# Moving weight splits to GpSimd, the centre tap to VectorE, and reordering transposes and row loads in a two-block transformer kernel

## What was changed

- The low parts of the context and of the k and v weights are computed by GpSimd instead of VectorE; q's stay on VectorE. ScalarE makes the context's high parts after the first head's silu instead of before the first head.
- The centre tap of the convolution, until now a scaled ScalarE copy from PSUM that began the sum, becomes a ninth tap on VectorE, whose first tap is a plain multiply.
- TensorE makes all ten column transposes and the 8x10 end factors first, and then the Fourier sums; the one-column sums (`mid`) follow all of the DFT instead of alternating with its second half. VectorE's copies follow the same order.
- The first k head starts with the context product (part 2), as the other k heads do.
- After the experts the rows are loaded in parts of 2, 3 and 3 tiles instead of 1, 3 and 4, and behind the loads of ak and av instead of ahead of them in the queue. A small Sqrt of ScalarE ahead of the row statistics is gone.

```diff
--- before.py
+++ after.py
@@ -208,7 +208,6 @@
         cx_sb = small[:, 3 * D:5 * D].rearrange("p (t n) -> p t n", t=CT)
         mask_in = ctx_hidden[:, 0:2 * NH * P]
         X_PARTS = ((0, 2), (2, 5), (5, 8))
-        X2_PARTS = ((0, 1), (1, 4), (4, 8))
         csil = lam_f[:, 0:KT * 32].rearrange("p (k c) -> p k c", k=KT)
         quarters = gcol[:, 14:16]
         adas = [pair[:, 4 * D + i * HALF:4 * D + (i + 1) * HALF] for i in range(2)]
@@ -807,7 +806,7 @@
             return kcT[:, h, c * P:(c + 1) * P] if c < CT else kT[:, h, (c - CT) * P:(c - CT + 1) * P]
 
         def x2_ready(eng, t):
-            name = f"x2_in{3 + next(i for i, q in enumerate(X2_PARTS) if t < q[1])}"
+            name = f"x2_in{3 + next(i for i, q in enumerate(X_PARTS) if t < q[1])}"
             eng.wait_ge(S(name), before(name) + 16)
 
         block = ctx.enter_context(nc.Block())
@@ -876,9 +875,9 @@
             for n in range(RING + 1, len(tiles)):
                 if n == n_moe:
                     moe_loads(sp)
-                if n == place["ak"]:
+                if n == place["bq"]:
                     sp.wait_ge(S("moe_sct"), 16 * NEXP)
-                    for i, (t0, t1) in enumerate(X2_PARTS):
+                    for i, (t0, t1) in enumerate(X_PARTS):
                         sp.dma_start(x1[:, t0:t1, :], scratch["acc"].rearrange("(t p) n -> p t n", p=P)[:, t0:t1, :]).then_inc(S(f"x2_in{3 + i}"), 16)
                         if i == 0:
                             x2_ready(sp, 0)
@@ -918,6 +917,11 @@
             pool.wait_ge(S("mod"), 3)
             pool.dma_start(scratch["ada"].rearrange("(c p) -> p c", p=P), adaT[:, 0:48], allow_slow_non_contiguous=True).then_inc(S("ada_out"), 16)
             pool.wait_ge(S("ada_out"), 16)
+            m2 = ScanSplit(pool)
+            m2.context()
+            for i in (1, 2):
+                for p in range(4):
+                    m2.weights(i, p)
             pool.wait_ge(S("mg_br"), 32)
             pool.dma_start(ga1b, scratch["ada"][2 * D:3 * D].partition_broadcast(P)).then_inc(S("ga1"), 16)
             for i in range(4):
@@ -1136,36 +1140,33 @@
                 for c in range(4):
                     j = 4 * part + c
                     jobs_mm(pe, "dft", j, 4, bank(j % 4), [(u_sb[:, k, span(c)], w[:, k, :]) for k in range(KT)])
-                    if part:
-                        mm = group(pe, bank(7)[:, 8 + c:9 + c], [(u_sb[:, k, span(c)], dftc[:, 2 * P:2 * P + 1]) for k in range(KT)])
+            for c in range(4):
+                mm = group(pe, bank(7)[:, 8 + c:9 + c], [(u_sb[:, k, span(c)], dftc[:, 2 * P:2 * P + 1]) for k in range(KT)])
             mm.then_inc(S("mid_mm"), 1)
 
-            def cols_pe(chunks):
-
-                for c in chunks:
-                    if c >= 2:
-                        pe.wait_ge(S("cols"), c - 1)
-                    for i, r in enumerate((rI, rF, rC, rM)):
-                        mm = pe.transpose(bank(4 + c % 2)[:, i * NG:(i + 1) * NG], r[:, span(c)], ident[0:NG, 0:NG])
-                    mm.then_inc(S("cols_mm"), 1)
-
             pe.wait_ge(S("rows"), 1)
-            emptied(pe, "dft", 8)
-            for c, chunks in enumerate(((0, 1), (2, 3, 4), (5, 6), (7, 8, 9))):
+            for c in range(NCH):
                 if c >= 2:
-                    pe.wait_ge(S("fu_ev"), 2 * (c - 1))
-                b = 2 * (c % 2)
-                pe.matmul(bank(b), dftc[:, 0:P], pq[:, 0, c, :], start=True, stop=True)
-                pe.matmul(bank(b + 1), dftc[:, P:2 * P], pq[:, 1, c, :], start=True, stop=True).then_inc(S("fu_mm"), 1)
-                cols_pe(chunks)
-            pe.wait_ge(S("mid"), 1)
-            pe.matmul(bank(7)[:, 0:4], dftc[:, 0:P], middle, start=True, stop=True).then_inc(S("fu_mm"), 1)
+                    pe.wait_ge(S("cols"), c - 1)
+                for i, r in enumerate((rI, rF, rC, rM)):
+                    mm = pe.transpose(bank(4 + c % 2)[:, i * NG:(i + 1) * NG], r[:, span(c)], ident[0:NG, 0:NG])
+                mm.then_inc(S("cols_mm"), 1)
             for d in range(2):
                 for h in range(NH):
                     e = P - 1 if d == 0 else 0
                     mm = pe.matmul(bank(6)[:, (4 * d + h) * NCH:(4 * d + h + 1) * NCH],
                                    sel[:, (4 * d + h) * P:(4 * d + h + 1) * P], rC[:, e:TTOT:P], start=True, stop=True)
             mm.then_inc(S("dn_mm"), 1)
+            emptied(pe, "dft", 8)
+
+            for c in range(4):
+                if c >= 2:
+                    pe.wait_ge(S("fu_ev"), 2 * (c - 1))
+                b = 2 * (c % 2)
+                pe.matmul(bank(b), dftc[:, 0:P], pq[:, 0, c, :], start=True, stop=True)
+                pe.matmul(bank(b + 1), dftc[:, P:2 * P], pq[:, 1, c, :], start=True, stop=True).then_inc(S("fu_mm"), 1)
+            pe.wait_ge(S("mid"), 1)
+            pe.matmul(bank(7)[:, 0:4], dftc[:, 0:P], middle, start=True, stop=True).then_inc(S("fu_mm"), 1)
             pe.wait_ge(S("fu_ev"), 9)
 
             lows = {key: ringr(slots[place[key]]) for key in "qkv"}
@@ -1176,7 +1177,7 @@
                     pe.wait_ge(S("qk_pad"), u - 1)
                 if u == NH:
                     pe.wait_ge(S("qkv_x_low"), before("qkv_x_low") + TT + len(CPARTS))
-                parts = [0, 1] if not qk else [0, 2, 1] if h == 0 else [2, 0, 1]
+                parts = ([2] if qk else []) + [0, 1]
                 for n in parts:
                     outp = bank(b + n)[:, 0:CTX] if n == 2 else bank(b + n)
                     for k in range(KT):
@@ -1670,7 +1671,6 @@
                     act.wait_ge(S("fu_ev"), 2 * (c - 1))
                 act.activation(sinp[c % 2], bank(2 * (c % 2) + 1), ACT.Copy).then_inc(S("sinp"), 1)
 
-            ss.context()
             act.wait_ge(S("pad_zero"), 4)
             for u in range(9):
                 if u in (NH - 1, 2 * NH - 1):
@@ -1682,17 +1682,11 @@
                         act.wait_ge(S("qk_conv"), u - 1)
                     grid = pads[u % 2].rearrange("p (y x) -> p y x", x=PADW)
                     for n in range(2):
-                        act.activation(grid[:, 1 + 8 * n:9 + 8 * n, 1:1 + GRID_W],
+                        ins = act.activation(grid[:, 1 + 8 * n:9 + 8 * n, 1:1 + GRID_W],
                                              bank(3 * (u % 2) + n).rearrange("p (y x) -> p y x", x=GRID_W), ACT.Copy)
                     if u >= 4:
-                        act.activation(cpads[u % 2][:, 1:1 + CTX], bank(3 * (u % 2) + 2)[:, 0:CTX], ACT.Copy)
-                    if u >= 2:
-                        act.wait_ge(S("qk_silu"), u - 1)
-                    centre = wconv[:, u * 9 + 4:u * 9 + 5]
-                    if u >= 4:
-                        act.activation(caccs[u % 2], bank(3 * (u % 2) + 2)[:, 0:CTX], ACT.Copy, scale=centre)
-                    act.activation(accs[u % 2], psum[:, 3 * (u % 2) * HALF:(3 * (u % 2) + 2) * HALF], ACT.Copy,
-                                   scale=centre).then_inc(S("qk_pad"), 1)
+                        ins = act.activation(cpads[u % 2][:, 1:1 + CTX], bank(3 * (u % 2) + 2)[:, 0:CTX], ACT.Copy)
+                    ins.then_inc(S("qk_pad"), 1)
                 if u >= 1:
                     v = u - 1
                     act.wait_ge(S("qk_conv"), v + 1)
@@ -1703,6 +1697,8 @@
                     if v >= 4:
                         ins = act.activation(kcT[:, v - 4, :], caccs[v % 2], ACT.Silu)
                     ins.then_inc(S("qk_silu"), 1)
+                if u == 1:
+                    ss.context()
             for i, c in enumerate(VORDER):
                 act.wait_ge(S("v_mm"), i + 1)
                 act.activation(vchunk(c)[:, :, 0:DH], bank(VBANK[i % 4]).rearrange("p (h n) -> p h n", h=NH), ACT.Copy).then_inc(S("v_ev"), 1)
@@ -2037,7 +2033,6 @@
 
             act.wait_ge(S("moe_y"), 2 * NEXP)
             s2.weights()
-            act.activation(stat[:, 62:63], epsc[:, 0:1], ACT.Sqrt)
             stats(0)
             root(0)
             stats(1)
@@ -2179,44 +2174,40 @@
             dft_dve(7)
             dve.wait_ge(S("mid_mm"), before("mid_mm") + 1)
             dve.tensor_copy(middle, bank(7)[:, 8:12]).then_inc(S("mid"), 1)
-
-            def cols_dve(chunks):
-                for c in chunks:
-                    dve.wait_ge(S("cols_mm"), c + 1)
-                    dve.tensor_copy(colv[:, c, :, :], bank(4 + c % 2)[:, 0:4 * NG].rearrange("p (a g) -> p a g", a=4)).then_inc(S("cols"), 1)
-
-            for c, chunks in enumerate(((0, 1, 2), (3, 4, 5), (6, 7), (8, 9))):
+            for c in range(NCH):
+                dve.wait_ge(S("cols_mm"), c + 1)
+                dve.tensor_copy(colv[:, c, :, :], bank(4 + c % 2)[:, 0:4 * NG].rearrange("p (a g) -> p a g", a=4)).then_inc(S("cols"), 1)
+            dve.wait_ge(S("dn_mm"), before("dn_mm") + 1)
+            dve.tensor_copy(dnb, bank(6)[:, 0:8 * NCH].rearrange("p (c n) -> p c n", c=8)).then_inc(S("dn"), 1)
+            dve.wait_ge(S("cols"), NCH)
```

(19 more changed lines are left out.)

## The program it belongs to

```python
def mlstm_inputs(p, rows, w_conv, b_gates):
    qk = jax.nn.silu(grid_conv(p[..., OFF_QK:OFF_V], w_conv, rows))   # 3x3, per channel
    q = to_heads(qk[..., :D_M])                                       # 4 heads of 128
    k = to_heads(qk[..., D_M:]) * (DH ** -0.5)
    v = to_heads(p[..., OFF_V:OFF_O])
    ...
def branch_merge(p, h_m, w_fourier, w_mlstm, w_out):
    u = p[..., OFF_F:OFF_QK].astype(jnp.float32).reshape(b, l, N_FG, FG)
    fu = jnp.fft.fft2(u, axes=(1, 3), norm='ortho').real
    ...
def first_block(...):
    pc = modulate(rmsnorm(ctx, g_norm1[l]), csh1, csc1) @ w_in[l]     # 256 context tokens
    px = modulate(rmsnorm(x, g_norm1[l]), sh1, sc1) @ w_in[l]         # 1024 tokens
    ...
    x = x + ga2 * expert_choice(hx2, w_router[l], w_gate_e[l], w_up_e[l], w_down_e[l])
    return rmsnorm(x, g_final)
```

## Where the time went without the edit

| what | value |
|---|---|
| median of 3 runs | 3101.72 us (3098.09 to 3106.8) |
| the profiled execution's own time | 3098.09 us |
| its span | 3096.3 us |
| PE busy | 2838.1 us (92%) |
| VectorE (DVE) busy | 1623.5 us (52%) |
| ScalarE (ACT) busy | 1331.3 us (43%) |
| GpSimd (POOL) busy | 163.8 us (5%) |
| mean granted TensorE clock | 0.959 |

### One profiled run, no edit

How to read it: one execution, slowest core, us unless ns; L and a number is a source line. 1 busy time by engine, 2 the same in 40 slices (tenths; PEclk the granted TensorE clock), 3 DMA queues, 4 the chain that set the end, 5 groups by cost and what they waited for, 6 DMA issues and landing times. The chain is left out here.

```text
span 3096.3 us, 38278 instructions
## 1 busy us (share of the span) xinstructions
PE 2838.1 (92%) x14090; PEld 2080.2 (67%) x14098; DVE 1623.5 (52%) x3168; ACT 1331.3 (43%) x2465; POOL 163.8 (5%) x180
## 2 busy tenths in 40 slices
PE   6999999999992899999996988899989989989998
PEld 3458885788782666666655765576677775866677
DVE  1257553343456666666635568454632657536433
ACT  2242253232242555555526447544632547436422
POOL 0000000000000011011106000000000000000000
PEclk8999999999995999999998999999999999999999
DMA  9611020323424799999974100211022201100121
GB/s 358 204 48 48 28 82 1 109 82 109 152 108 177 267 364 362 360 365 365 366 221 157 41 21 8 55 28 42 15 88 76 95 14 46 38 18 19 55 82 55
DMA packets 177163, 396.99 MB, mean 128 GB/s; under 512 B 7268, under 2 KB 8324, under 8 KB 176496
## 3 DMA queue, kind: packets, MB, share of 16 engines
q1 hardware_dynamic: 159280, 331.37, 30.7%
q0 software_dynamic: 17584, 63.53, 6.3%
q10 hardware_dynamic: 144, 0.01, 0.0%
HBM read 359.17 MB, written 35.71 MB: 128 GB/s over the span
## 5 line engine op out<-in xcount | busy, mean ns | idle before, releaser
L762 PE MATMUL psum<-ring_r,kctx_r 128*128 128x512 f32 (+1 forms) x544 | 213.3, 392 | 0.0
L762 PE MATMUL psum<-ring_r,cols_r 128*128 128x512 f32 (+1 forms) x544 | 212.8, 391 | 0.0
L1931 ACT ACTIVATE ring<-ring,att 128x256 f32<-128x256 f32 (+7 forms) x256 | 173.1, 677 | 66.9 <-DVE att L2529 66.9
L1466 PE MATMUL psum<-wide 64*128 64x512 f32 (+2 forms) x704 | 153.9, 520 | 23.4 <-DVE att L2529 20.4
L2394 DVE TENSOR_TENSOR ring_r<-ring,pair_r 128x1024 fp32r<-128x1024 f32 x128 | 148.1, 1220 | 24.1 <-ACT pair_r L1826 24.1
L1349 PE MATMUL psum<-ring_r,wide_r 128*128 128x512 f32 x384 | 151.3, 394 | 0.0
L1484 PE MATMUL psum<-ident,ring 128*128 128x128 f32 x640 | 119.7, 294 | 26.1 <-ACT sel_wT L1943 16.1
L1484 PEld LDWEIGHTS psum<-ident,ring 128*128 128x128 f32 x640 | 68.4, 142 | 104.1 <-issue 71.1
L601 DVE TENSOR_TENSOR ring_r<-ring,ring_r 128x1024 fp32r<-128x1024 f32 x48 | 58.8, 1225 | 129.7 <-ACT ring_r L598 129.2
L1292 PE MATMUL psum<-small_r,ring_r 128*128 128x512 f32 x320 | 125.8, 393 | 0.8 <-DVE pair L2284 0.8
L1294 PE MATMUL psum<-small_r,ring_r 128*128 128x512 f32 x320 | 126.3, 395 | 0.0
(11 more groups left out here) (508 smaller groups left out, 6985.9 us busy)
## 6 DMA issues: line engine op xcount, KB each, us to landing
ring<-in_w_gate SPq DMA_DIRECT2D x64, 1024.0 KB, 8.8
ring<-in_w_up SPq DMA_DIRECT2D x32, 1024.0 KB, 9.5
hidden<-in_w_up SPq DMA_DIRECT2D x32, 1024.0 KB, 9.6
hidden<-in_w_down SPq DMA_DIRECT2D x32, 1024.0 KB, 7.3
pair<-in_w_down SPq DMA_DIRECT2D x32, 1024.0 KB, 7.8
ring<-in_w_ada SPq DMA_DIRECT2D x24, 1024.0 KB, 13.9
ring<-in_w_in SPq DMA_DIRECT2D x24, 1024.0 KB, 7.3
ring<-in_even_w_in SPq DMA_DIRECT2D x16, 1024.0 KB, 13.5
```

Of the source, the lines that this page charges most:

```text
L762: self.eng.matmul(outp, XHIGH[b][:, k, :], low[:, k, 0:wd], start=False, stop=False)
L1466: mm = pe.matmul(bank(2 * (q % 2) + h)[:, 0:n], qT2[row, c, span(b)], kT2[row, 0 if name == "C" else c, k:k + n], start=True, stop=not dia ...
L1931: act.activation(sv, sv, ACT.Exp, bias=nmx[:, q:q + 1], scale=-1.0, accum_out=esum[:, r:r + 1]).then_inc(S(name + "_e"), 1)
```

## Forecast, written ahead of the run

The prediction took TensorE's chain to bound the kernel in both places where the change acts. It summed 3101.7 + 4.5 (Fourier stage) + 4 (q to k) + 2.5 (k to v) = 3112.7, so 3113 us, range 3100 to 3127.

## Measured

Change in run time: +0.88%.

The changed kernel took 3129.72 us (median of 4 runs, 3127.75 to 3131.8) against 3103.02 us of the kernel before in the same comparison. Over all 29 executions of the changed kernel the ratio is 1.0088, 95% interval 1.0073 to 1.0104, some 27 us slower. The forecast of slower held; its size, 11 us, did not, and the median lies 2.7 us above the upper end of the stated range, 3127 us.

A forecast was written before the change was run, and what follows sets the result against it.

The forecast's parts named there:

- The forecast of slower: Whole kernel: slower than before, forecast 3113 us, chance 0.56; faster had 0.09, within 0.3% had 0.35.
- The third step: Switches between heads: GpSimd's subtractions deliver the last pieces late, +4 us from q to k and +2.5 from k to v.
- The ninth tap off the path: Convolution in the heads: the tap moved to VectorE, about 1 us a head, costs nothing; TensorE runs up to two heads ahead.
- The Fourier stage, +4.5 us: Fourier sums: transposes put first cost 4 to 5 us, a 2.3 us wait follows, faster sums return part; +4.5 us.
- The row loads, "0 in sum": After the experts: early weights compete with the last scatter, while later rows arrive earlier; 0 in sum.
- The larger first part and the missing Sqrt: After the experts: the first row load doubles and the table load returns, both within the 0 in sum.
- The way to end faster, 3095 us: GpSimd doesn't collide, its 4 us head start closes both switches' waits, early rows save 5 us; faster had chance 0.09.

## Review

### Why the direction was right and the size wrong

The main cause: the change loses in three places that add up. Putting TensorE's small matmuls in one row cost about 10 us, requesting the next layer's weights ahead of the row loads about 10 us, and giving the splits to GpSimd about 7 us. With each undone alone the kernel took 1.0056, 1.0057 and 1.0065 times as long as before instead of 1.0088, which is 9.9, 9.6 and 7.1 us of 3101, together 26.6 of the 27 us measured. Each of these ratios has an interval of 5.6 to 7.1 us to either side, so that they add up this closely is partly luck; the stretches of the traces, 10.7, 14.1 and 8.4 us shorter with each undone, carry the claim.

Two steps of the prediction failed. It put the row loads behind the experts at 0 us, and they cost 12.7 us in the trace. And it put the Fourier stage at +4.5 us without a term for TensorE's clock, and it cost 10.6 us. The third step, +6.5 us for the splits on GpSimd, came out at +6.9.

**The splits on GpSimd: right, mechanism and size.** The prediction supposed that GpSimd's subtractions take turns with VectorE's taps of the convolution, so that the last piece of k's weight is ready about 10 us after the last q matmul (10.2 measured), and gave +4 us at the switch to k and +2.5 at that to v. Measured: +3.1 from the first q head to the first v chunk and +3.8 from there to v's last products; before the change TensorE waited 3.1 and 1.8 us for the pieces, after it 6.7 and 4.4. Four GpSimd subtractions took 12.97 us (3.2 each, against 2.34 us of one in the trace of the kernel before), and VectorE's seven taps 17.12 instead of 9.21 us. So the work of 4.62 us on VectorE became 12.97 on GpSimd and took 7.9 us from VectorE besides. With the splits back on VectorE the stretch from the first q head to v's last products fell from 169.3 to 160.9 us. The Trainium skill, SBUF — State Buffer, under "SBUF: two separate sides", says that a VectorE operation with two SBUF inputs and a GpSimd operation that reads SBUF hold a shared pair of ports one at a time, each for its whole instruction. The trace nearly agrees: the taps at their old pace and four subtractions at 2.34 us would take 9.21 + 9.36 = 18.6 us one after the other, and both were done in 17.12 us.

**The ninth tap off the path: right.** The prediction gave the convolution's centre tap, moved back to VectorE, nothing. The kernel that kept it there and had the splits on VectorE too took 106.9 us from the first q head to the first v chunk, the same as before the change.

**The Fourier stage, +4.5 us: the wait right, the size wrong; the term left out is the clock.** The prediction counted a bare wait of 2.3 us behind the last sum (2.05 measured) and transposes that no longer fill waits, and took all durations from rows at full clock. But the clock had been full with the old order, in which wide products stood between the small ones. In the changed kernel TensorE is busy from 213 to 234 us, until 231 with small matmuls alone, and has a granted clock of 0.51. There the 64 one-column matmuls took 11.51 us instead of 7.4, the end factors 3.56 instead of 1.95, the first Fourier sum 3.2 instead of 1.9: 4.1 + 1.6 + 1.3 = 7.0 us of the stage's 10.6. The 3.6 us that remain are the order that was priced and the transposes' own loss by the clock: the 40 took 5.0 us in a row at 0.50, and at the pace of the first 16 in the kernel where they began at full clock, 0.84 us for 8, they would take an estimated 4.2. With the whole order restored the clock was 1.00 and the stage took 75.4 us instead of 86.1. It isn't one block alone: with only the one-column sums split up the clock fell to 0.50 in the transposes and end factors (82.0 us), and with only the transposes and end factors put back it fell in the one-column sums (82.7 us). The Trainium skill, TensorE: Matmul & The Clock Gate, says under "What's actually happening" that the throttled state is the default and activity releases it. The trace shows the throttled level here although the profile has TensorE busy for 21.00 of 21.00 us, so the clock has to be read from its own column and not from the busy time.

**The row loads, "0 in sum": wrong, and the largest single miss.** After the experts, the next layer's weights are requested ahead of the rows that the experts have added to. The prediction named both sides, competition with the last scatter and later tiles that come sooner, and let them cancel without pricing either. Measured: the scatter 4.4 us later, the first rows 11.9 us later, 3.5 us given back by the tiles behind. With the weights behind the rows again and the parts of two tiles kept, the first part landed after 4.8 us instead of 15.1, so only 1.6 of the 11.9 us are the larger part. A hint of the price stood in the trace of the kernel before: there the two early weight loads were followed by four more, which together with the later row loads kept the DMA engines busy from 1640 to 1660 us (shares of 1.03 and 1.01), and in the changed kernel exactly these four stood in the way of scatter and rows. With the row loads ahead of the weights again the stretch fell from 63.0 to 48.9 us. It is the engines' load, and not the place in the queue: with the rows issued from ScalarE's queue and the weights still early, they landed after 14.3 us instead of 15.1, the stretch took 61.4 us, and the kernel took 1.0085 times as long as before. The Trainium skill, DMA: Bandwidth & Descriptors, says under "Issuing engines are not separate DMA queues" that transfers issued by different engines end up on the same 16 DMA engines and interleave; this run agrees.

**The larger first part and the missing Sqrt: harmless, as assumed.** ScalarE's table load of 1.28 us, which the small Sqrt had brought ahead of the rows, came back behind them, but during GpSimd's 2.3 us of the same tile: from the rows' arrival to the first normalised tile it was 4.9 us against 4.8. With only the loads' place undone the stretch was 1.4 us shorter than before the change, so parts of 2, 3 and 3 tiles are if anything better.

**The way to end faster, 3095 us, did not come.** It lay below the range that the prediction gave, from 3100 us, and both of its conditions failed: GpSimd did collide with VectorE, and the rows came later instead of earlier.

Open: why the six weight loads and the scatter move so few bytes at a full DMA share. The trace of the changed kernel shows 178 GB/s at a share of 1.04 in 1630 to 1640 us, and 406 GB/s at 1.05 in 215 to 217 us; no run took this apart. Nor was it tried to hold back only one of the two weight tiles. And no run held the clock and changed the order alone, so the split of the Fourier stage's 10.6 us between the two is worked out from durations.

### What to carry to other kernels

A transfer that is off the path is not free when a short one on the path is about to start: price it by what stays on the DMA engines at that moment, and issue the short one first; another queue did not help here. Small matmuls between wide ones were cheaper here than the same ones in a row (7.4 against 11.5 us for the 64 of one column), because TensorE's clock is part of their price: when an order is changed, ask of every stretch what clock it will be given, even where TensorE stays busy. Work moved to GpSimd must be compared with VectorE's time plus what it takes from VectorE while both run.

### What was not expected of the hardware

- The granted clock was 0.51 from 213 to 234 us with TensorE busy without a gap (21.00 of 21.00 us), in a row of one-column matmuls, 36x36 transposes and 36x10 products. With the one-column matmuls split up again it was 1.00 in them and still fell to 0.50 in the transposes behind them.
- The same row of 64 one-column matmuls took 11.4 to 11.6 us in four kernels and 8.75 in a fifth, as the clock did not fall at the same point in each.
- A separate DMA queue gave the row loads little: 14.3 us against 15.1, and 0.9 us of the kernel's time, inside the intervals.
- GpSimd's small subtractions beside VectorE's taps: one of 128x256 took 1.71 us in the changed kernel, where VectorE had needed 0.42.
